# Attention in steps of two items, tile 5 last in the gate, and 22 constant products at the start, in a two-layer decoder step

## The diff under test

The attention runs in pairs of items. The scores of two items (four heads) are computed back to back, each item in its half of the two score banks; then come the values of the pair before last and the transposes of the pair before, eight in a row, even items in the turn bank and odd ones in the bank of the statistics. VectorE's reads and ScalarE's exponentials of the memory wait for both items of a pair. Between pairs stands a whole projection. The last two items of layer 0 get their transposes beside the last memory projection and their values ahead of the first output projection. The items of layer 1 are placed as a pair and a single one. In the gate, tile 5 is the last to be multiplied and the last that the output projection of layer 1 reads. The constant products at the start go from 10 to 22.

```diff
--- before.py
+++ after.py
@@ -79,7 +79,7 @@
 
 
 XQ, VG = 6, 8
-OUT_ORDER = [list(range(KD)), [6, 7, 0, 2, 3, 5, 1, 4]]
+OUT_ORDER = [list(range(KD)), [6, 7, 0, 2, 3, 1, 4, 5]]
 
 
 GATE_ORDER = OUT_ORDER[1][2:]
@@ -128,6 +128,15 @@
     return i + (len(ITEMS[0]) if l else 0)
 
 
+def pair_end(n):
+
+    return min(n // 2 * 2 + 2, len(ITEMS[0]) + len(ITEMS[1]))
+
+
+def turn_bank(n):
+    return B_STAT if n % 2 else B_TURN
+
+
 def schedule():
 
     s = []
@@ -168,39 +177,31 @@
         between()
         s.append(("rest", n))
 
-    def tick(l, i, *filler, then=None, last=None):
-
-
-        def on(j, kind):
+    def item(l, kind, *js):
+
+        for j in js:
             if 0 <= j < len(ITEMS[l]):
                 s.append((kind, l, j))
-        on(i, "scores")
-        on(i - 3, "values")
-
-        narrow = 0 <= i - 3 < len(ITEMS[l]) and ITEMS[l][i - 3][0] in ("win_ext", "mem_ext")
-        on(i - 2, "turn")
-        on(i, "top")
+
+    def more(l, j):
+        s.append(("more_values", l, j))
+
+    def pair(a, *key, first=None, then=None):
+
+
+        item(0, "scores", a, a + 1)
+        item(0, "values", a - 4, a - 3)
+        item(0, "turn", a - 2, a - 1)
+        for x in first or ():
+            s.append(x)
+        item(0, "top", a, a + 1)
         for x in then or ():
             s.append(x)
-        on(i, "exp")
-        on(i - 2, "take")
-        on(i - 1, "pnorm")
-        if filler:
-            *key, half = filler
-            n = FIRST_UNIT[BLOCK_NO[tuple(key)]]
-            if half in ("whole", "first"):
-                s.append(("unit", n))
-            if narrow and half == "whole":
-                on(i - 3, "more_values")
-            if half in ("whole", "second"):
-                s.append(("rest", n))
-        if narrow and not (filler and half == "whole"):
-            on(i - 3, "more_values")
-        on(i - 3, "output")
-        if filler and half in ("whole", "second"):
-            evict(*key)
-        if last:
-            s.append(last)
+        item(0, "exp", a, a + 1)
+        item(0, "take", a - 2, a - 1)
+        item(0, "output", a - 4, a - 3)
+        item(0, "pnorm", a, a + 1)
+        project(*key)
 
     def residual(kind, l, t, w):
 
@@ -215,8 +216,11 @@
         for t in range(KD):
             if (l, t) == (0, 0):
 
+                item(0, "values", 8, 9)
                 s.append(("unit", FIRST_UNIT[BLOCK_NO["out", 0, 0]]))
-                tick(0, 12)
+                more(0, 9)
+                item(0, "output", 8, 9)
+                total("mk", 1, use=False)
                 s.append(("rest", FIRST_UNIT[BLOCK_NO["out", 0, 0]]))
                 evict("out", 0, 0)
                 s.append(("scale", 1, 0))
@@ -288,22 +292,32 @@
     evict("mk", 0, 1)
     square("mk", 0)
     block("v", 0, 1)
-    fill = [("mv", 0, 0, "whole")] + [(kind, l, t, half) for kind, l, t in
-                                      (("mv", 0, 1), ("mk", 1, 0), ("mk", 1, 1), ("mv", 1, 0), ("mv", 1, 1))
-                                      for half in ("first", "second")] + [()]
-    for i, filler in enumerate(fill):
-        then = None
-        if i == 0:
-
-            then = [("v_turn",), ("sum", ("mk", 0)), ("root", ("mk", 0)), ("half_mul", ("mk", 0))]
-        if i == 6:
-            s.append(("store_mk", 0))
-        if i == 9:
-            square("mk", 1)
-        tick(0, i, *filler, then=then, last=("mv_turn", 0) if i == 3 else None)
-        if i == 3:
-            use("mk", 0)
-    total("mk", 1, use=False)
+
+    pair(0, "mv", 0, 0, first=[("sum", ("mk", 0)), ("root", ("mk", 0)), ("v_turn",)], then=[("half_mul", ("mk", 0))])
+    s.append(("v_take",))
+    evict("mv", 0, 0)
+    pair(2, "mv", 0, 1)
+    s.append(("store_v",))
+    use("mk", 0)
+    evict("mv", 0, 1)
+    pair(4, "mk", 1, 0)
+    s.append(("mv_turn", 0))
+    s.append(("store_mk", 0))
+    evict("mk", 1, 0)
+    pair(6, "mk", 1, 1)
+    evict("mk", 1, 1)
+    pair(8, "mv", 1, 0)
+    square("mk", 1)
+    evict("mv", 1, 0)
+    item(0, "values", 6)
+    item(0, "turn", 8, 9)
+    s.append(("unit", FIRST_UNIT[BLOCK_NO["mv", 1, 1]]))
+    more(0, 6)
+    item(0, "values", 7)
+    item(0, "output", 6, 7)
+    item(0, "take", 8, 9)
+    s.append(("rest", FIRST_UNIT[BLOCK_NO["mv", 1, 1]]))
+    evict("mv", 1, 1)
     out_and_ffn(0)
 
 
@@ -320,17 +334,36 @@
     for t in range(3):
         s.append(("gelu", "vg", t))
     block("vg", 1, 3)
-    tick(1, 0, "vg", 1, 4, "whole")
-    tick(1, 1, "vg", 1, 5, "whole")
-    tick(1, 2, "u", 1, 0, "whole")
+    item(1, "scores", 0, 1)
+    item(1, "top", 0, 1)
+    item(1, "exp", 0, 1)
+    item(1, "pnorm", 0, 1)
+    block("vg", 1, 4)
+    block("vg", 1, 5)
+    item(1, "scores", 2)
+    item(1, "turn", 0, 1)
+    item(1, "top", 2)
+    item(1, "exp", 2)
+    item(1, "take", 0, 1)
+    item(1, "pnorm", 2)
+    block("u", 1, 0)
+    item(1, "values", 0, 1)
+    item(1, "turn", 2)
+    item(1, "output", 0, 1)
     for t in range(3, 6):
         s.append(("gelu", "vg", t))
-    tick(1, 3, "u", 1, 1, "whole")
+    item(1, "take", 2)
     square("vg")
+    block("u", 1, 1)
     reduce("vg")
-    tick(1, 4, "u", 1, 2, "whole")
+    item(1, "values", 2)
+    s.append(("unit", FIRST_UNIT[BLOCK_NO["u", 1, 2]]))
     total("vg")
-    tick(1, 5, "u", 1, 3, "whole")
+    more(1, 2)
+    s.append(("rest", FIRST_UNIT[BLOCK_NO["u", 1, 2]]))
+    item(1, "output", 2)
+    evict("u", 1, 2)
+    block("u", 1, 3)
     for t in range(4):
         s.append(("gelu", "u", t))
     s.append(("unit", FIRST_UNIT[BLOCK_NO["u", 1, 4]]))
@@ -345,12 +378,13 @@
     s.append(("gate_mul", 0))
     s.append(("gate_mul", 2))
     s.append(("gate_sum", 1))
+    s.append(("gate_mul", 3))
+    s.append(("gate_sum", 2))
+    s.append(("gate_mul", 1))
+    s.append(("gate_mul", 4))
     evict("u", 1, 5)
     s.append(("gelu", "u", 5))
-    s.append(("gate_mul", 3))
-    s.append(("gate_sum", 2))
-    for t in (5, 1, 4):
-        s.append(("gate_mul", t))
+    s.append(("gate_mul", 5))
     out_and_ffn(1)
     return s
 
@@ -638,7 +672,7 @@
         def _(pe):
 
             pe.wait_ge(zeroed, 1)
-            for _ in range(10):
+            for _ in range(22):
                 pe.matmul(ps[:, B_STAT, 0:P], ones[:, :], ones[:, :], start=True, stop=True)
 
             def unit(n, rest=False):
@@ -689,11 +723,17 @@
                 if rest:
                     ins.then_inc(unit_done, 1)
 
+            def before(step, kind):
+                return sum(x[0] == kind for x in STEPS[:STEPS.index(step)])
+
             def stat_free(key):
                 j = STAT_ORDER.index(key)
                 if j:
 
                     pe.wait_ge(rooted, j)
+
+                if before(("sum", key), "take"):
+                    pe.wait_ge(took, before(("sum", key), "take"))
 
             def sums(key):
                 stat_free(key)
@@ -743,10 +783,11 @@
 
                 kind, q = ITEMS[l][i]
                 n = item_no(l, i)
-                if n >= 1:
-
-                    before = (ITEMS[0] + ITEMS[1])[n - 1][0]
-                    pe.wait_ge(topped if before in ("win", "win_ext") else exped, n)
+                c = 256 * (n % 2)
+                if n >= 1 and n % 2 == 0:
+
+                    last = (ITEMS[0] + ITEMS[1])[n - 1][0]
+                    pe.wait_ge(topped if last in ("win", "win_ext") else exped, n)
                 if kind in ("mem", "win"):
                     if kind == "mem" and q == 0:
                         pe.wait_ge(normed, max(nth("mul", ("xq", l)), nth("mul", ("mk", l))))
@@ -756,7 +797,7 @@
                         rows = slice(64 * half, 64 * half + 64)
                         queries, keys = ((z[rows, XQ + q, QUERY], mem_k[rows, l, q, :]) if kind == "mem" else
                                          (z[rows, q, QUERY], k_all[rows, q // 3, 0:256]))
-                        ins = pe.matmul(ps[:, B_SCORE + half, 0:256], queries, keys, start=True, stop=True)
+                        ins = pe.matmul(ps[:, B_SCORE + half, c:c + 256], queries, keys, start=True, stop=True)
                 else:
 
                     pe.wait_ge(ext_filled, nth("ext_fill", kind[:3], l))
...
@@ -780,23 +821,26 @@
                 n = item_no(l, i)
                 pe.wait_ge(pnormed, n + 1)
 
-                if n >= 1:
-                    pe.wait_ge(took, n)
-                else:
+
+                bank = turn_bank(n)
+                if n >= 2:
+                    pe.wait_ge(took, n - 1)
+                if n == 0:
                     pe.wait_ge(v_took, 2)
-                turns_between = [x for x in STEPS[:STEPS.index(("turn", l, i))] if x[0] == "mv_turn"]
-                if turns_between:
-                    pe.wait_ge(mv_took, len(turns_between))
+                if n % 2:
+                    pe.wait_ge(rooted, before(("turn", l, i), "sum"))
+                elif before(("turn", l, i), "mv_turn"):
+                    pe.wait_ge(mv_took, before(("turn", l, i), "mv_turn"))
```

(37 more changed lines are left out.)

## The computation

```python
def sink_gqa_attention(q, k, v, dist, valid, slopes, sinks):       # layer 0, 12 heads, 4 kv heads, head_dim 64
    ...
    s = jnp.einsum('...qhgd,...khd->...hgqk', qg, k).astype(jnp.float32) * (hd ** -0.5)
    s = s - slopes.reshape(A_KV_HEADS, A_GROUP, 1, 1) * dist[..., None, None, :, :]
    s = jnp.where(valid[..., None, None, :, :], s, NEG)
    m = jnp.maximum(jnp.max(s, axis=-1, keepdims=True), sink)
    e = jnp.exp(s - m)
    p = e / (jnp.sum(e, axis=-1, keepdims=True) + jnp.exp(sink - m))
    o = jnp.einsum('...hgqk,...khd->...qhgd', p.astype(v.dtype), v)

def memory_attention(q, mk, mv):                                   # both layers, 4 heads, 256 memory tokens
    s = jnp.einsum('nthd,nmhd->nhtm', q, mk).astype(jnp.float32) * (HEAD_DIM ** -0.5)
    p = jax.nn.softmax(s, axis=-1)
    o = jnp.einsum('nhtm,nmhd->nthd', p.astype(mv.dtype), mv)

def chunk_spatial_gate(u, vn, w_s, b_s):                           # layer 1
    ...
    mixed = jnp.einsum('gij,ncjgd->ncigd', w, vc) + b_s[:, :L].T[None, None, :, :, None]
    return u * mixed.reshape(n, t, B_WIDTH)

# layer: x = x + concat([mixer(z), memory_attention(z_xq)]) @ w_out
#        x = x + (silu(conv3(rms_norm(x) @ w_g)) * (rms_norm(x) @ w_u)) @ w_down
```

## The kernel as it stood

| what | value |
|---|---|
| time, median of 2 runs | 413.2 us (412.89 to 413.51) |
| the profiled execution's own time | 412.27 us |
| its span, slowest core; all cores | 410.6 us; 407.0 to 410.6 us |
| TensorE busy: matmuls, weight loads | 402.5 us (98%), 383.2 us |
| VectorE, ScalarE, GpSimd busy | 162.9, 102.4, 69.1 us |
| VectorE, ScalarE busy between 55 and 70 us | 12.21, 9.05 us |
| granted clock of TensorE, 5 to 9, 9 to 12, 12 to 16, 16 to 24 us | 0.95, 0.50, 0.57, 1.00 |
| DMA share, 24 to 60, 60 to 93 us | 0.99, 0.51 |
| chain that ended last | TensorE 93%, VectorE 2%, DMA 2% |

### Profiler output for the unedited kernel

How to read it: one execution, slowest core, us unless ns; L and a number is a source line. 1 busy time by engine, 2 the same in 40 slices (tenths; PEclk the granted TensorE clock), 3 DMA queues, 4 the chain that set the end, 5 groups by cost and what they waited for, 6 DMA issues and landing times.

```text
span 410.6 us, 8451 instructions; the slowest of 8 cores (407.0 to 410.6 us)
## 1 busy us (share of the span) xinstructions
PE 402.5 (98%) x3244; PEld 383.2 (93%) x3244; DVE 162.9 (40%) x518; ACT 102.4 (25%) x237; POOL 69.1 (17%) x235
## 2 busy tenths in 40 slices
PE   6999999999999999999999999999999999999997
PEld 5998877778999999999999997989999999999997
DVE  3467867544653333333111145644433333330000
ACT  3123155442232222122000136621522222220000
POOL 1069920000012222222000000000122212220000
PEclk9799999999999999999999999999999999999999
DMA  7999999313899899898999996599989999999700
GB/s 214 312 334 338 323 325 303 131 53 99 249 293 310 295 279 291 286 265 252 278 278 310 320 307 205 155 188 281 306 289 292 283 284 293 274 258 259 251 15 14
DMA packets 31847, 103.56 MB, mean 252 GB/s; under 512 B 4000, under 2 KB 5792, under 8 KB 31680
## 3 DMA queue, kind: packets, MB, share of 16 engines
q1 hardware_dynamic: 29088, 100.09, 80.1%
q10 hardware_dynamic: 2720, 2.94, 2.2%
HBM read 100.37 MB, written 2.90 MB: 252 GB/s over the span
## 4 chain that ended last, share of the span: by engine, by line
PE 93%; DVE 2%; DMA 2%; ACT 1%; issue 1%; SPq 0%; DVEq 0%; ACTq 0%
PE ps L687 84%; DMA w<-in_w 2%; PE ps L799 2%; PE ps L852 1%; PE ps L759 1%; PE ps L715 1%; PE ps L838 1%; DVE rt L1171 1%; PE ps L773 1%; PE ps L871 0%; DVE z L1175 0%; ACT L981 0%; PE ps L708 0%; PE ps L737 0%; PE ps L711 0%
## 5 line engine op out<-in xcount | busy, mean ns | idle before, releaser
L687 PE MATMUL ps<-h,w 128*128 128x134 f32 (+2 forms) x1824 | 223.6, 284 | 2.9 <-DMA w<-in_w 2.9
L687 PEld LDWEIGHTS ps<-h,w 128*128 128x128 f32 x1824 | 218.1, 192 | 6.8 <-DMA w<-in_w 3.3
L687 PE MATMUL ps<-g,w 128*128 128x134 f32 x704 | 81.0, 277 | 0.0
L687 PEld LDWEIGHTS ps<-g,w 128*128 128x128 f32 x704 | 80.8, 190 | 0.0
L618 POOL COPY state_out<-a_buf 128x4 f32<-128x4 f32 x44 | 8.2, 186 | 208.0 <-DVE a_buf L1103 208.0
L1008 ACT ACTIVATE c_buf<-a_buf,cst 128x136 f32<-128x136 f32 x44 | 22.0, 500 | 84.5 <-DVE a_buf L1103 82.7
L1090 DVE TENSOR_TENSOR x<-x,ps 128x134 f32<-128x134 f32 (+1 forms) x32 | 9.4, 294 | 79.9 <-PE ps L687 79.8
L1102 DVE TENSOR_TENSOR a_buf<-ps,factors 128x4 f32<-128x4 f32 x44 | 7.2, 163 | 78.1 <-PE ps L687 77.6
L687 PEld LDWEIGHTS ps<-z,w 128*128 128x128 f32 x256 | 30.0, 190 | 1.4 <-DVE z L1318 0.7
L687 PE MATMUL ps<-z,w 128*128 128x136 f32 (+1 forms) x256 | 30.7, 280 | 0.6 <-DVE z L1318 0.5
L687 PE MATMUL ps<-hm,w 128*128 128x256 f32 x128 | 30.0, 380 | 0.0
(11 more groups left out here) (138 smaller groups left out, 265.6 us busy)
## 6 DMA issues: line engine op xcount, KB each, us to landing
w<-in_w SPq DMA_DIRECT2D x169, 512.0 KB, 5.8
w<-in_w SPq DMA_DIRECT2D x16, 384.0 KB, 5.7
mem_x<-in_mem_t SPq DMA_DIRECT2D x1, 1024.0 KB, 19.0
x<-in_x_t SPq DMA_DIRECT2D x2, 272.0 KB, 5.4
out_y<-x ACTq DMA_DIRECT2D x4, 136.0 KB, 1.7
w<-in_w SPq DMA_DIRECT2D x2, 256.0 KB, 6.4
x_halo<-in_x_halo SPq DMA_DIRECT2D x2, 256.0 KB, 14.3
s_mk<-in_s_mk SPq DMA_DIRECT2D x1, 512.0 KB, 13.6
```

Of the source, the lines that this page charges most:

```text
L687: ins = pe.matmul(unit_out(b), w[:, n % RING, (k - k0) * P:(k - k0 + 1) * P], operand, start=(k0 + i == 0), stop=(k0 + i == end))
```

## Timing with the edit

New time over old: 0.9843, so faster.

The changed kernel takes 406.33 us (median of 9 runs) against 412.91 us (8 runs) of the kernel before: ratio 0.9843, 95% interval 0.9831 to 0.9855, so 6.0 to 7.0 us less. The forecast was 408.9 us, between 406.2 and 412.0 us, so the time lies 0.1 us inside the lower bound.

A forecast was written before the change was run, and what follows sets the result against it. TensorE was taken to bound the kernel, busy 402.5 of 410.6 us. The prediction stated 413.2 - 2.2 - 1.5 - 1.0 + 0.8 = 407.7 us, gave back 1.2 us and forecast 408.9 us, between 406.2 and 412.0 us.

The forecast's parts named there:

- The attention term: In the attention steps, half as many switches of shape save 0.3 to 0.4 us in each of five pairs; 1.5 us taken.
- The waits: TensorE's 0.7 us wait ahead of the memory values and 0.5 us on the gate's product go; 1.0 us taken.
- The start: At the opening projections, twelve further products fill TensorE's first pause for weights; if the clock stays up, 2.2 us return.
- The two charges: 0.8 us for new waits, with maxima and exponentials in bursts; 1.2 us because the start's gain may meet the weight stream.
- The fear of such waits: Strongest way to a slower kernel: VectorE bursts delay each pair's transposes by 1.5 us, five times, ending near 416 us.

## Looking back

### Why the predicted range held, and which of its terms were off

**The main cause.** The kernel became 6.6 us faster (412.91 to 406.33 us), and the largest part of it, 2.9 us, came because TensorE, which is busy for 98% of the span and sets it, now does its attention work in fewer and longer runs of one shape. Three waits that ended gave 1.6 us more, and a start with 22 constant products instead of ten up to 1.5 us. The stretch from the first window scores to the second norm sum (the attention of layer 0) fell from 63.28 to 60.43 us, the attention of layer 1 by 0.91 us. With the two items of a pair done in turn, and everything else as changed, that first stretch took 61.99 us: 1.56 us came back, of which 0.25 is a wait and 1.3 are breaks between shapes, as the same 32 records of one step took 3.53 instead of 3.07 us with no wait. The other 1.6 of the 2.9 us are read from rows of the two kernels, below, and no run tried them alone. The Trainium skill, "TensorEngine Tiling (Array Packing)", section "Key Properties", says that a change of the tiling mode drains TensorE. These rows agree that a change costs time, without showing that it is a drain: the second item of a pair costs 0.42 us for its scores where a single one costs 0.64, and 0.49 us for its values where a single one costs 0.59.

**The attention term was too small.** The prediction had 0.3 to 0.4 us a pair from half as many changes of shape, 1.5 us in all for five pairs. The size of a pair of window items was right: 0.37 us by the rows of one step (1.28 + 1.18 + 0.98 us less 1.06 + 1.08 + 0.93 us). The count was not, since only three of the five pairs join two window items, and the other two join items of different shapes. Over the stretch, on core 1, the window scores gave 0.61 us, their values 0.42 and the transposes 0.27, 1.3 us together. What the prediction left out are the projections. Before, they were cut in halves between the items, at 1.82 us a half; whole ones take 3.55 us, and in the stretch that makes 0.45 us (21.82 to 21.37 us for the same 96 records), with 0.29 us more in the output projection (15.20 to 14.91 us for 128 records). It left out layer 1 too, where on core 1 the projections gave 0.43 us (22.01 to 21.58 us for 184 records, now in seven runs of one shape and not nine), scores, values and transposes 0.39 and a wait that ended 0.16. The two attention stretches together gave 3.76 us, of which 0.7 and 0.2 are waits that ended.

**The waits were right in kind.** The prediction had 1.0 us from two waits. The one ahead of the memory values was a turn from TensorE through VectorE and back, between the values of the window's leftover columns and those of the first memory item: with that turn put back alone, the attention stretch of layer 0 was 0.76 us longer. The other was TensorE waiting in layer 1's output projection for a tile that VectorE gates: with the gate's old order put back alone the stretch from that projection to the next norm sum grew from 16.52 to 17.26 us, 0.74 us for a wait shown as 0.54, so a wait can cost more than the profile shows as idle. Together 1.5 us.

**The start was priced too high, most of all for the mean core.** The prediction took 2.2 us for every core, from the half-rate records at 9.6 us. With 10 products put back the kernel took 407.95 us, 1.6 us more; the kernel before with 22 products took 410.72 us against 412.79. In both comparisons the slowest core moved by 1.5 us but the mean core by only 0.5 us. With 22 products the first projection begins later, at 8.4 us on the mean of the cores and not at 6.5 as before, which a core with early weights pays for; a core whose weights are a little late gains. How this comes about is in the rows of two cores. On a core with ten products TensorE waits 5.08 us for the second weights, the granted clock is 0.81 and then 0.72 (a mixture of 2.4 and 1.2 GHz), and the next 16 records take 3.49 us instead of 2. The Trainium skill, "TensorE: Matmul & The Clock Gate", section "HAM oscillation — how this bites in real kernels", tells of the same: work that follows a wait for a load starts at the low clock. This core's rows agree. On a core of the changed kernel TensorE waits 0.91 us, the clock stays at 1.00, and the next 8 records take 1.19 us. Twenty-two products are no cure either. With 22 of them and the gate's old order a core still waited 2.06 us, to 11.86 us, and its clock fell to 0.50 between 14 and 16 us; it reached the first norm sum at 14.82 us, as late as the worst core with ten products (14.74 us). Such starts are not rare. In the changed kernel no core in nine runs ended more than 1.3 us behind the median core, but in three kernels that differ from it only behind the start (items in turn, the gate's old order, the wait for VectorE's output put back) one did so by 2.4 us or more in five of ten runs, and with ten products in four of fourteen. Less their longer stretches, the slowest cores of the first two come to 405.9 and 405.6 us, nearer the 406.2 us of ten products than the 404.6 us of the changed kernel. So the 1.5 us hold for the runs compared, and luck in the arrival of weights has a part in them that these runs do not separate.

**The two charges did not come.** The prediction charged 0.8 us for bursts on VectorE and gave back 1.2 us for a start that meets the stream of weights. VectorE was busier (12.97 us between 55 and 70 us, 12.25 before, both on core 1), yet TensorE waited for it nowhere; the one new wait is 0.2 us for ScalarE, in the gate, where that stretch grew by 0.16 us. No core waited for weights after its second projection, and the feed-forward stretch is 121.78 us in both kernels, so what was won earlier reached the end whole. The fear of such waits was not idle: with the items in turn and the projection cut in halves between them, TensorE waited 5.4 us and the kernel took 415.61 us.

**The sum was added wrongly.** The terms of the prediction (2.2, 1.5 and 1.0 us off, 0.8 us on) lead from 413.2 to 409.3 us and not to the 407.7 us that it states, and with the 1.2 us given back to 410.5 us and not to 408.9. So the forecast stood 1.6 us nearer to the result than its own reasons did, and that was luck: they give 2.7 us, less than half of the 6.6 measured. The range held by 0.1 us (406.33 against a bound of 406.2 us). Set right by what was measured, the terms are 1.5 us for the start on the slowest core, 2.9 for the attention without its waits, 1.6 for the three waits with what hangs on them, and 0.16 against, in the gate: 5.8 us. The slowest core's span fell by 6.2 us as the mean over all runs (410.8 to 404.6), the time by 6.0 to 7.0; the few tenths between lie in how late the slowest core starts from run to run, and were not taken apart further.

### What to carry to other kernels

Where TensorE is busy nearly all the time, its row can still hide time in changes of shape: compare the distance between two starts with that of the same records in a longer run of one shape, and group work of one shape, with enough full-shape work between the groups for the other engines to answer. Divide both traces at landmarks that they share and compare the stretches core by core; that separated three gains of 0.7 to 2.9 us to 0.1 us, where the times of whole runs scatter by 2 us. A start that waits for loads differs from core to core and from run to run, so judge it by the slowest core over many runs, and be slow to credit a change with a lucky set of them.

### What the runs showed of the hardware

- The granted clock of the page does not show the slow first stretch. On core 1 before, the ten products took 0.23 us a record and the 8 records of the first projection 2.18 us, about half the rate of the same records later (2.94 us for 24), while the row reads 1.00 from 0 to 9 us. It reads 1.00 from 9 to 16 us too, where the next 16 records took 3.97 us. The length of a record is the safer sign.
- The idle time that the profile shows is not always the price: 0.70 us of idle ahead of the values cost 0.76 us, and 0.54 us in the middle of a projection cost 0.74 us.
- The same program on eight cores agrees in the stretch behind the first scores to 0.1 us (60.41 to 60.52 us after, 63.27 to 63.29 before), and differs by up to 3.6 us in reaching it (47.7 to 51.3 us before).
- A wait can cost more than its length, on some cores only. With the items in turn and the projection in halves, the same 5.4 us of waits left seven cores at 68.0 us for the stretch and one at 69.7 us, where the granted clock read 0.87 over the ten us that followed the longest of them.
